# A hybrid encoder layer on one core: products in mixed groups with key chunks, three buffers of high parts, statistics and sums in PSUM

### Which function is being tuned?

```python
h = rms_norm(x, g_mix)
x_rnn, g_rnn, x_conf, g_br = split(h @ w_in)           # 1024 x 6144
xc = depthwise_conv(x_rnn, 4 taps)
y_a = (rg_lru_bidirectional(xc) * gelu(g_rnn)) @ w_rnn_out   # gates: 16 heads of 64x64, two directions
c = depthwise_conv(c_val * sigmoid(c_gate), 31 taps)
y_b = silu(layer_norm(c)) @ w_conf_out
x = x + (sigmoid(gate_a) * y_a + sigmoid(gate_b) * y_b) @ w_out
x = x + cross_attention(rms_norm(x), rms_norm(mem))    # 4 heads, w_q, w_kv, w_o of 1024 x 1024 each, 256 memory rows
x = x + moe(rms_norm(x))                               # top 4 of 32 experts, clamped SwiGLU, 12 MB of weights each
return rms_norm(x, g_final)
```

### What does the change do?

The products of the first stage go in mixed groups of five (`cg`, `cv`, `xr`, `gr` and a key chunk `k`), with the memory statistic `sum_m2` behind the first product; the value chunks `v` move behind `wo` and the attention scores. Within a product the two halves of 128 columns alternate for every slice of channels. There are three buffers of high parts and four raw slots; a low part is written over its raw chunk, and a raw slot is reloaded when the product that uses it is done. ScalarE makes almost all high parts, each behind a fixed earlier step. The norm statistics stay in their PSUM bank, the input gates and the merge sums go to the PSUM tile that the scans use. The constants of the recurrence are worked out ahead of the first norm, the 4-tap convolutions are spread over the groups, and the order in which the expert slots are preloaded changes. The diff is cut to its core:

```diff
-PRE_SLOTS = 3
-SPLIT_BUFS = 2
+PRE_SLOTS = 4
+SPLIT_BUFS = 3
...
 PRODUCTS = (
-    [("sum_x2", 0)] + [(n, 0) for n in ("cg", "cv", "xr", "gr")] + [("sum_m2", 0)]
-    + [(n, i) for i in range(1, 4) for n in ("cg", "cv", "xr", "gr")]
-    + [("k", i) for i in range(4)]
-    + [(n, i) for i in range(4) for n in ("ra0", "ri0")] + [("ga", 0)]
-    + [("ga", 1), ("ga", 2), ("ln_mean", 0), ("ga", 3), ("gb", 0), ("ln_var", 0)]
-    + [(n, i) for i in range(4) for n in ("ra1", "ri1")] + [("gb", 1), ("gb", 2), ("gb", 3)]
+    [("sum_x2", 0), ("cg", 0), ("sum_m2", 0)] + [(n, 0) for n in ("cv", "xr", "gr", "k")]
+    + [(n, i) for i in range(1, 4) for n in ("cg", "cv", "xr", "gr", "k")]
+    + [(n, i) for i in range(4) for n in ("ra0", "ri0")]
+    + [("ga", 0), ("ln_mean", 0), ("ga", 1), ("ga", 2), ("ln_var", 0), ("ga", 3), ("gb", 0), ("gb", 1)]
+    + [(n, i) for i in range(4) for n in ("ra1", "ri1")] + [("gb", 2), ("gb", 3)]
     + [("yb", i) for i in range(4)] + [("ya", i) for i in range(4)]
-    + [("v", 0)]
-    + [("wo", i) for i in range(4)] + [("v", 1), ("sum_x1", 0), ("v", 2), ("v", 3)]
+    + [("wo", i) for i in range(4)] + [("v", 0), ("sum_x1", 0), ("v", 1), ("v", 2)]
     + [("q", i) for i in range(4)]
-    + [("score", h) for h in range(HEADS)]
+    + [("score", h) for h in range(HEADS)] + [("v", 3)]
...
-        w_lo = split_tile("w_lo", [P, SPLIT_BUFS, KT, COLS], place["ring"] + SPLIT_BUFS * CHUNK * 4)
-        lru_gate_w = ring[:, 4:6, :].rearrange("p s (a m n) -> p (s a) m n", m=KT, n=P)
-        memT = ring[:, 6, :].rearrange("p (k t) -> p k t", k=KT)
-        lru_t = ring[:, 8, :].rearrange("p (k t) -> p k t", k=KT)
-        xc = ring[:, 7, :].rearrange("p (k t) -> p k t", k=KT)
-        pre_slot = [ring[:, MAIN_SLOTS - PRE_SLOTS + i, :].rearrange("p (k n) -> p k n", k=KT)
-                    for i in range(PRE_SLOTS)]
+        w_lo = split_tile("w_lo", [P, PRE_SLOTS, KT, COLS], place["ring"] + SPLIT_BUFS * CHUNK * 4)
+        pre_slot = [ring[:, SPLIT_BUFS + i, :].rearrange("p (k n) -> p k n", k=KT) for i in range(PRE_SLOTS)]
+        lru_gate_w = ring[:, 7:9, :].rearrange("p s (a m n) -> p (s a) m n", m=KT, n=P)
+        swish_hi = split_tile("swish_hi", [P, KT, T], place["ring"] + 7 * CHUNK * 4)
+        memT = ring[:, 9, :].rearrange("p (k t) -> p k t", k=KT)
+        xc = ring[:, 10, :].rearrange("p (k t) -> p k t", k=KT)
+        lru_t = ring[:, 11, :].rearrange("p (k t) -> p k t", k=KT)
...
-            def former_used(n):
-                if CHUNKS[n] in SPLIT_AT:
-                    s = SPLIT_AT[CHUNKS[n]]
-                    sp.wait_ge(w_lo_ready[s % SPLIT_BUFS], 2 * (s // SPLIT_BUFS) + 2)
-                else:
-                    wait_product(sp, *CHUNKS[n])
             def load_projection(n):
                 name, i = CHUNKS[n]
                 w, col = sources[name]
                 src = w[:, col + COLS * i:col + COLS * (i + 1)].rearrange("(k p) n -> p k n", p=P)
                 if n >= PRE_SLOTS:
-                    former_used(n - PRE_SLOTS)
+                    wait_product(sp, *CHUNKS[n - PRE_SLOTS])
...
-                if s >= SPLIT_BUFS:
-                    wait_product(pool, *SPLIT[s - SPLIT_BUFS])
                 for half, ks in enumerate((slice(0, HALF), slice(HALF, KT))):
                     pool.wait_ge(w_hi_ready[b], 2 * (s // SPLIT_BUFS) + half + 1)
-                    pool.tensor_tensor(w_lo[:, b, ks, :], pre_slot[n % PRE_SLOTS][:, ks, :], w_hi[:, b, ks, :],
-                                       ALU.subtract).then_inc(w_lo_ready[b], 1)
+                    pool.tensor_tensor(w_lo[:, n % PRE_SLOTS, ks, :], pre_slot[n % PRE_SLOTS][:, ks, :],
+                                       w_hi[:, b, ks, :], ALU.subtract).then_inc(w_lo_ready[b], 1)
...
+            def split_after(name, i):
+                split_w(*SPLIT[SPLIT_AT[(name, i)] + SPLIT_BUFS])
...
+            for i in range(4):
                 wait_product(a, "cg", i)
                 if i >= 2:
                     a.wait_ge(glu_ready, i - 1)
                 a.activation(sig[:, i % 2], ps("cg", i)[:], ACT.Sigmoid).then_inc(sig_ready, 1)
-                split_w("gr", i)
-                following = (("cg", i + 1), ("cv", i + 1)) if i < 3 else (("k", 0), ("k", 1))
-                split_w(*following[0])
+                split_after("cg", i)
+                if i == 0:
+                    root(2, stat("sum_m2"))
+                    for k in range(KT):
+                        a.wait_ge(mem_ready, k + 1)
+                        a.activation(lru_hi[:, k, :], memT[:, k, :], ACT.Copy).then_inc(mem_hi, 1)
+                split_after("cv", i)
                 wait_product(a, "xr", i)
                 a.activation(xr[:, 2 * i:2 * i + 2, LRU_LEFT:LRU_LEFT + T], pair(ps("xr", i)),
                              ACT.Copy).then_inc(xr_ready, 1)
-                split_w(*following[1])
+                split_after("xr", i)
                 wait_product(a, "gr", i)
                 a.activation(gl[:, 2 * i:2 * i + 2, :], pair(ps("gr", i)),
                              ACT.Gelu_apprx_tanh).then_inc(gl_ready, 1)
-                if i == 1:
-                    root(2, mstat)
-            for i in range(4):
-                split_w(*(("k", 2), ("k", 3), ("ga", 0), ("ga", 1))[i])
+                split_after("gr", i)
                 wait_product(a, "k", i)
                 a.activation(keyT[:, 2 * i:2 * i + 2, :], pair(ps("k", i)), ACT.Copy).then_inc(k_ready, 1)
-            def copy_v(i):
-                wait_product(a, "v", i)
-                a.activation(val[:, :, COLS * i:COLS * (i + 1)], pair(ps("v", i)), ACT.Copy).then_inc(v_ready, 1)
+                split_after("k", i)
...
             lru_sigmoids(0)
+            a.wait_ge(conv_ready, 4)
+            merge_gate("ga", 0)
+            split_after("ga", 0)
             lru_tanhs(0)
-            split_w("ga", 2)
             lru_exponentials(0)
-            split_w("ga", 3)
-            a.wait_ge(conv_ready, 4)
-            a.wait_ge(xc_ready, 4)
-            a.wait_ge(lru_exp, KT)
             lru_powers(0)
-            merge_gate("ga", 0, P_GATE_B, gate_a)
-            merge_gate("ga", 1, P_GATE_B, gate_a)
-            split_w("gb", 0)
+            a.wait_ge(centred, 1)
+            a.activation(ln_squares, cv[:], ACT.Square).then_inc(ln_sq, 1)
+            split_after("ga", 1)
             lru_roots(0)
-            a.wait_ge(centred, 1)
-            a.wait_ge(xc_ready, 4)
-            a.activation(ln_squares, cv[:], ACT.Square).then_inc(ln_sq, 1)
-            merge_gate("ga", 2, P_GATE_B, gate_a)
-            root(3, stat)
-            merge_gate("ga", 3, P_GATE_B, gate_a)
-            wait_product(a, "ln_var")
-            a.wait_ge(lru_scanned, KT)
-            merge_gate("gb", 0, P_GATE_B + 1, gate_b)
-            lru_sigmoids(1)
-            split_w("gb", 2)
+            split_after("ga", 2)
+            root(3, stat("ln_var"))
+            merge_gate("ga", 1)
+            merge_gate("ga", 2)
+            merge_gate("ga", 3)
+            split_after("ga", 3)
+            merge_gate("gb", 0)
+            split_after("gb", 0)
             a.wait_ge(ln_ready, 1)
             for m in range(KT):
                 a.activation(cv[:, m, :], cv[:, m, :], ACT.Silu, bias=par[:, m, P_LN_B:P_LN_B + 1],
                              scale=par[:, m, P_LN_G:P_LN_G + 1]).then_inc(swish_ready, 1)
-            split_w("gb", 3)
-            merge_gate("gb", 1, P_GATE_B + 1, gate_b)
+            merge_gate("gb", 1)
+            split_after("gb", 1)
+            lru_sigmoids(1)
             lru_tanhs(1)
-            split_w("yb", 0)
             lru_exponentials(1)
-            a.wait_ge(lru_exp, 2 * KT)
+            split_after("gb", 2)
             lru_powers(1)
-            split_w("yb", 1)
             lru_roots(1)
-            split_w("yb", 2)
-            merge_gate("gb", 2, P_GATE_B + 1, gate_b)
-            merge_gate("gb", 3, P_GATE_B + 1, gate_b)
-            split_w("yb", 3)
+            split_after("gb", 3)
+            merge_gate("gb", 2)
+            merge_gate("gb", 3)
+            split_after("yb", 0)
             for i in range(4):
                 a.wait_ge(lru_ready, i + 1)
-                a.activation(lru_hi[:, 2 * i:2 * i + 2, :], gl[:, 2 * i:2 * i + 2, :], ACT.Copy).then_inc(lr_hi, 1)
-            split_w("ya", 0)
-            split_w("ya", 1)
-            wait_product(a, "yb", 3)
+                a.activation(lru_hi[:, 2 * i:2 * i + 2, :], scan_in[i], ACT.Copy).then_inc(lr_hi, 1)
+                if i == 1:
+                    split_after("yb", 1)
+            split_after("yb", 2)
+            split_after("yb", 3)
...
                 hi, lo = parts
-                for m in range(2):
-                    for k in range(KT):
-                        if m == 0 and k % HALF == 0:
-                            pe.wait_ge(w_lo_ready[b], 2 * (s // SPLIT_BUFS) + k // HALF + 1)
-                        if arrives and m == 0:
```

(150 more changed lines are left out.)

139 lines of the change are left out of this document (69 added, 70 removed).

### What does the profiler show before the change?

How to read it: one execution, slowest core, us unless ns; L and a number is a source line. 1 busy time by engine, 2 the same in 40 slices (tenths; PEclk the granted TensorE clock), 3 DMA queues, 4 the chain that set the end, 5 groups by cost and what they waited for, 6 DMA issues and landing times.

```text
span 1391.4 us, 17858 instructions
## 1 busy us (share of the span) xinstructions
PE 1308.2 (94%) x6920; PEld 664.1 (48%) x6920; DVE 453.2 (33%) x874; ACT 329.2 (24%) x484; POOL 243.5 (18%) x111
## 2 busy tenths in 40 slices
PE   5887998899999999999999999999999999999997
PEld 5886997899994333333333333322333332233332
DVE  5999986773232211112111121111211111121111
ACT  5443589512522111111111111111111111111111
POOL 5565845762730000000000000000000000000000
PEclk9998999999998999999999999999999999999999
DMA  8343533456737999999999999999999999999994
GB/s 249 126 149 122 182 122 101 142 183 238 276 105 281 417 416 418 418 418 418 417 417 417 418 418 418 418 416 417 418 418 418 418 417 417 418 418 419 418 418 164
DMA packets 132155, 462.66 MB, mean 333 GB/s; under 512 B 12436, under 2 KB 65812, under 8 KB 99221
## 3 DMA queue, kind: packets, MB, share of 16 engines
q1 hardware_dynamic: 131826, 460.88, 83.7%
q10 hardware_dynamic: 290, 1.26, 0.2%
HBM read 461.06 MB, written 1.05 MB: 332 GB/s over the span
## 4 chain that ended last, share of the span: by engine, by line
PE 46%; SPq 31%; DVE 14%; issue 4%; ACT 3%; DMA 2%; DVEq 0%; ACTq 0%
SPq L330 24%; PE bank L941 17%; PE bank L962 8%; SPq L362 6%; PE bank L736 4%; PE bank L738 3%; PE bank L737 3%; DVE y_ps L1066 3%; PE bank L934 2%; DMA ring<-in_exp_w_up 2%; PE bank L719 1%; PE y_ps L906 1%; PE bank L701 1%; DVE ring L1019 1%; ACT w_hi L459 1%
## 5 line engine op out<-in xcount | busy, mean ns | idle before, releaser
L941 PE MATMUL bank<-ring,lru_a 128*64 128x512 f32 x1536 | 356.6, 616 | 15.9 <-DMA ring<-in_exp_w_up 15.9
L441 POOL TENSOR_TENSOR w_lo<-ring,w_hi 128x1024 fp32r<-128x1024 f32 x96 | 238.0, 2502 | 168.3 <-ACT w_hi L459 111.4
L941 PEld LDWEIGHTS bank<-ring,lru_a 128*64 128x64 f32 x1536 | 108.2, 141 | 261.3 <-issue 211.1
L736 PE MATMUL bank<-x_hi,w_hi 128*128 128x256 f32 x640 | 187.2, 292 | 31.7 <-DVE glu L1077 14.1
L1320 DVE TENSOR_SCALAR val<-bank 128x512 f32<-128x512 f32 x32 | 22.1, 692 | 516.9 <-PE bank L941 516.9
L737 PE MATMUL bank<-x_hi,w_lo 128*128 128x256 f32 x640 | 184.2, 288 | 0.0
L962 PE MATMUL bank<-ring,lru_a 128*64 128x512 f32 x768 | 170.1, 596 | 0.0
L736 PEld LDWEIGHTS bank<-x_hi,w_hi 128*128 128x128 f32 x640 | 126.1, 197 | 35.4 <-DVE glu L1077 14.7
L670 ACT ACTIVATE val<-val 128x512 f32<-128x512 f32 x32 | 20.2, 630 | 512.0 <-DVE val L1320 512.0
L738 PE MATMUL bank<-h_lo,w_hi 128*128 128x256 f32 x448 | 130.6, 292 | 0.0
L737 PEld LDWEIGHTS bank<-x_hi,w_lo 128*128 128x128 f32 x640 | 125.5, 196 | 0.2
(11 more groups left out here) (249 smaller groups left out, 1365.5 us busy)
## 6 DMA issues: line engine op xcount, KB each, us to landing
ring<-in_exp_w_up SPq DMA_DIRECT2D x192, 1024.0 KB, 19.0
ring<-in_exp_w_down SPq DMA_DIRECT2D x96, 1024.0 KB, 23.1
ring<-in_w_in SPq DMA_DIRECT2D x24, 1024.0 KB, 5.2
glu<-in_exp_w_up SPq DMA_DIRECT2D x16, 1024.0 KB, 15.4
xr<-in_exp_w_up SPq DMA_DIRECT2D x16, 1024.0 KB, 17.2
gl<-in_exp_w_up SPq DMA_DIRECT2D x16, 1024.0 KB, 19.0
hT<-in_exp_w_up SPq DMA_DIRECT2D x16, 1024.0 KB, 20.3
ring<-in_xa_w_kv SPq DMA_DIRECT2D x8, 1024.0 KB, 5.4
```

Source lines behind the costliest of these rows:

```text
L441: pool.tensor_tensor(w_lo[:, b, ks, :], pre_slot[n % PRE_SLOTS][:, ks, :], w_hi[:, b, ks, :], ALU.subtract).then_inc(w_lo_ready[b], 1)
L736: nc.tensor.matmul(d, w_hi[:, b, k, cols], hi[:, k, :], start=k == 0, stop=False)
L941: last = nc.tensor.matmul(dst[CAP * half:CAP * (half + 1), :], xg[:, k % 4, CAP * (k // 4):CAP * (k // 4 + 1)], w[:, col + 512 * half:col ...
```

### What were the times without the change?

| | us |
|---|---|
| median of 3 runs | 1393.03 (1392.6 to 1394.75) |
| the profiled execution, its own time | 1393.13 |
| its span in the trace | 1391.4 |
| TensorE busy | 1308.2 (94%) |
| VectorE busy | 453.2 (33%) |
| ScalarE busy | 329.2 (24%) |
| GpSimd busy | 243.5 (18%) |

### Faster or slower?

New time over old: 0.9951, so close to no change.

| | before | after |
|---|---|---|
| median, us (6 executions each) | 1393.89 (1392.27 to 1394.99) | 1387.24 (1385.89 to 1413.48) |
| ratio to before | | 0.9951, 95% interval 0.9937 to 0.9965 |
| profiled execution: time, span | 1393.13, 1391.4 | 1386.53, 1384.8 |
| VectorE busy, us | 453.2 | 393.3 |
| first gate products start (trace) | 166.7 | 149.9 |

One execution of the changed kernel was in a slower state (1413.48 us, at a granted clock of 0.909 instead of about 0.97); without it the median is 1386.99 us, and the ratio leaves it out.

The account below looks back on a forecast made before the run. The prediction took full DMA engines to bound the expert stage and a TensorE stream with holes the projection stage ahead. Its terms, 14 + 5 + 3 + 3 + 4 - 7 = 22 us, gave 1371 us, range 1358 to 1386.

Parts of the forecast that it names:

- the end moves one for one with the start of the expert stage: Expert stage, DMA engines full at 418 GB/s: it ends a fixed time after its first job starts.
- every hole closed in the projection stage reaches the end: Projection stage, a TensorE stream with holes: each hole closed there should reach the end one for one.
- the waits for the gated products (14.1 us) and the memory statistic (5.2 us) would go: TensorE's waits behind VectorE's convolutions in the projection stage: 14.1 and 5.2 us should both vanish.
- TensorE should no longer wait: Groups of five products: 32 us of TensorE beside about 28 us of VectorE, so TensorE stays busy.
- The merge sums in PSUM: Four merge sums of 2160 ns fall to about 0.7 us each; mostly hidden by TensorE, counted as 3 us.
- ScalarE has a longer queue ... I charge 7 us: Ahead of the second direction's gates, TensorE should wait for its banks behind ScalarE's longer queue: 7 us lost.
- The named other side: The 48 split products each wait 0.7 us for weights from slots held longer: 34 us more, 1405 us; slower 0.04.

### Why the direction of the prediction was right and its size wrong

The main cause of the measured outcome: up to the end of the products with `w_rnn_out` the changed kernel had gained 22.5 us (the next product starts at 273.3 instead of 295.8 us in the traces), and it gave back 17.4 us of them before the attention (whose first products start at 378.7 instead of 383.8 us), because ScalarE's new order puts roundings of query weights that are not loaded yet ahead of the norm of the residual. The run that moved only these three roundings behind the norm, with all the rest of the change kept, lost 0.5 us on the same stretch, and took 1369.49 us against 1387.24 us, at a ratio of 0.9828 to the kernel before instead of 0.9951. That is 24.4 us below the kernel before, near the 22 us forecast. The agreement is partly luck: the sum left out a part that gives 15.9 us by itself in the kernel before, and a wait of 11.8 us.

Point by point:

- That the end moves one for one with the start of the expert stage was right. Over seven kernels that start ran from 409.6 to 437.6 us and the span from 1362.0 to 1391.4 us, together within 1.5 us. The DMA moved 418 GB/s in the expert stage before and after. That every hole closed in the projection stage reaches the end was not: of 22.5 us closed by 273 us, 6.4 reached the expert stage, as new holes opened behind them.
- That the waits for the gated products (14.1 us) and the memory statistic (5.2 us) would go was right by the list of waits, but "TensorE should no longer wait" was wrong. The estimate took 32 us of TensorE for a group of five products, from a stretch at a clock of 0.80, beside 28 us of VectorE. VectorE's 28 us were right (its gated products start 28.4 us apart). But without holes TensorE's clock stood at 1.00 and an operation took 116 ns, so its group took about 28 us too. TensorE, which begins its groups ahead of VectorE, was done at 138.1 us and waited 11.8 us for VectorE's last 4-tap convolution. With that convolution 12 taps earlier the time was 1380.15 us instead of 1387.24. What TensorE saved by the higher clock thus went into this wait, and the stretch of 140 to 175 us, which has the wait in it, stood at 0.80 itself.
- A part that moves the gate products as far as the whole change does was not in the sum at all: the constants of the recurrence. Moved ahead alone, in the kernel before, they bring the gate products from 166.7 to 150.2 us (149.9 us with the whole change) and the time to 1378.02 us, a gain of 15.9 us. These some 25 tiny operations held VectorE from 25.0 to 52.7 us there (4.7 us of it a wait for ScalarE's exponential), ahead of the first gated product, because GpSimd was subtracting low parts at the same time: 0.17 us for such an operation on its own, up to 2.4 us beside a subtraction. The prediction put the waits of 14.1 and 5.2 us down to the convolutions and the memory norm; with the constants ahead and both of these left in place, 7.2 of the 19.3 us remained. The parts do not add up: with the constants put back in the changed kernel, the gate products start 7.2 us later and the time is only 3 us longer (1390.27 us), since VectorE waits there in any case for the memory's sum and its root, 5.9 and 4.3 us.
- The merge sums in PSUM were forecast at about 0.7 us each instead of 2160 ns and took 696 ns. The memory norm fell from 1734 to 474 ns an operation, the products with the input gates from 1788 to 690 ns. The Trainium skill, "SBUF — State Buffer", section "Who interferes with whom", says that a VectorE instruction with two SBUF inputs contends with a GpSimd instruction that reads SBUF, and one with at most one SBUF input, outside its two-port modes, does not. By that rule the trace agrees: the operations that got a PSUM input fell by a factor of 2.6 to 3.7, and three of the memory norm's took 468 to 482 ns wholly beside a subtraction on GpSimd. A sum of two SBUF operands whose result now goes to PSUM still takes 1917 ns in the mean, 690 ns when GpSimd is idle and 2173 to 2624 beside it.
- The step that failed is a term of the sum, the charge "ScalarE has a longer queue ... I charge 7 us", placed ahead of the second direction's gates. At that place the changed kernel lost little: the second direction's gate products took 12.9 us instead of 9.6, and between the first gate products and the end of the products with `w_rnn_out` it gained another 5.6 us. The loss of 17.4 us was further back: two loads of query weights, each about 5 us, with their roundings ahead of the norm of the residual, so that TensorE waited 5.0 us for the residual's squares and 5.7 us ahead of the first query product, and 315 to 350 us ran at a clock of 0.90. The sum counted the results that ScalarE owes TensorE at one place, and not what each entry of its queue waits for.
- The named other side, that each product would wait 0.7 us for its weights because a slot is held until its product is done, pointed at the right rule and the wrong victim. The products did not wait for their weights: TensorE's waits in the changed kernel name none. The norm did, which needs no weights, because it shares a queue with their roundings. With the roundings behind the norm, the same slots and buffers leave no wait for weights in TensorE's list either.

What stays open: what two further reorderings are worth, the roundings behind the high parts of the merged pairs and behind the softmax exponentials. Added to the run with the query roundings behind the norm, they took waits of 1.0 and 2.2 us away in the trace, and the median went from 1369.49 to 1366.95 us, with overlapping intervals of the ratios. Whether the mixing of the key products gives time by itself was not tried.

### What carries over to other kernels?

Before an entry is put into an engine's program, ask what it waits for and what stands behind it: an engine that is 25% busy can still set the end, if an entry that waits for a load stands ahead of a short chain that everything needs. Here the slots that were held longer did their harm at such a place, and not where they were used. And when a stretch is credited with closing holes, price the other engine's share at the clock that the full stretch will have, and look for runs of tiny operations beside a busy GpSimd: here each that had its operands in SBUF and met a subtraction cost up to 2.4 us instead of 0.17.

### What was not expected of the hardware?

- VectorE operations on 128x16 elements (0.17 us each) took 2.2 to 2.4 us when GpSimd was in a subtraction of 128x1024 elements from SBUF (2.4 us each). They ended when the subtraction did: two in the kernel before end at 38.7 and 41.0 us, beside two subtractions of 36.2 to 41.0 us.
- TensorE's operations of this kind (128x128 by 128x256, rounded float32) came every 116 ns at a granted clock of 1.00, from 70 to 105 us of the changed kernel; in the stretch of the kernel before that had holes and a clock of 0.80 its busy time was 132 ns an operation. Closing the holes there gave back more than the holes.
- A reciprocal of 128x256 elements took 1.77 us on VectorE with its operand in PSUM and 1.75 us with it in SBUF, where a multiply-add by two constants of the same size took 0.42 us.
